# Gain rows in feature order, a second residual turned token tile by token tile, and squares per half at the end

**Profiler page.** The page is one execution under the profiler, slowest core; times in us unless marked ns, Lnnn a source line. Parts: engine busy times, 40 slices in busy tenths (PEclk is TensorE's granted clock), DMA queues, the critical chain, the costliest instruction groups (busy, mean ns, idle before and its releaser), DMA issues.

```text
span 1855.2 us, 23532 instructions
## 1 busy us (share of the span) xinstructions
PE 1797.0 (97%) x8834; PEld 1447.2 (78%) x8834; DVE 1227.7 (66%) x1773; ACT 705.7 (38%) x934; POOL 174.6 (9%) x45
## 2 busy tenths in 40 slices
PE   7999999999999999999999999799989999999998
PEld 7895788888887997788888887687656778888886
DVE  5357787867867446878778688764676465454556
ACT  5323442433324413443333233437576432222222
POOL 0000000000000000000000000000120233344331
PEclk9999999999999999999999999799989999999999
DMA  6330333333342242233333433323200213222321
GB/s 261 114 114 23 136 114 136 113 136 113 118 151 71 91 137 69 81 119 118 119 129 113 137 130 117 133 79 137 80 1 2 88 48 108 96 90 90 104 100 68
DMA packets 29199, 194.23 MB, mean 105 GB/s; under 512 B 3664, under 2 KB 4048, under 8 KB 6864
## 3 DMA queue, kind: packets, MB, share of 16 engines
q1 hardware_dynamic: 22752, 156.77, 24.0%
q10 hardware_dynamic: 6384, 36.58, 6.0%
HBM read 187.04 MB, written 2.11 MB: 102 GB/s over the span
## 4 chain that ended last, share of the span: by engine, by line
PE 86%; DVE 6%; issue 4%; ACT 3%; DMA 1%; DVEq 0%; SPq 0%; ACTq 0%; PEldq 0%
PE ps L475 27%; PE ps L476 26%; PE ps L477 26%; DMA raw<-in_weights 1%; PE ps L628 1%; PE ps L640 1%; DVE pb L2146 1%; PE ps L886 0%; DVE yg L2178 0%; ACT wh L1044 0%; PE ps L555 0%; PE ps L612 0%; DMA x<-in_xin 0%; DVE k L1771 0%; PE ps L959 0%
## 5 line engine op out<-in xcount | busy, mean ns | idle before, releaser
L475 PE MATMUL ps<-xh,wh 128*128 128x512 f32 x1440 | 571.0, 397 | 15.9 <-DVE xl L1627 9.7
L476 PE MATMUL ps<-xl,wh 128*128 128x512 f32 x1440 | 563.0, 391 | 0.0
L477 PE MATMUL ps<-xh,wl 128*128 128x512 f32 x1440 | 562.6, 391 | 0.0
L1044 ACT ACTIVATE wh<-raw 128x2048 fp32r<-128x2048 f32 x144 | 275.4, 1914 | 447.0 <-DMA raw<-in_weights 446.2
L475 PEld LDWEIGHTS ps<-xh,wh 128*128 128x128 f32 x1440 | 272.0, 189 | 79.5 <-issue 22.0
L447 POOL TENSOR_TENSOR wl<-raw,wh 128x2048 fp32r<-128x2048 f32 x36 | 165.9, 4609 | 1636.6 <-ACT wh L1044 1636.6
L1665 DVE TENSOR_TENSOR wl<-raw,wh 128x2048 fp32r<-128x2048 f32 x108 | 246.9, 2286 | 107.4 <-ACT wh L1044 107.3
L476 PEld LDWEIGHTS ps<-xl,wh 128*128 128x128 f32 x1440 | 272.0, 189 | 57.4 <-issue 2.4
L477 PEld LDWEIGHTS ps<-xh,wl 128*128 128x128 f32 x1440 | 271.7, 189 | 57.3
L2241 DVE TENSOR_TENSOR ymix<-ymix,ps 128x512 f32<-128x512 f32 x112 | 74.3, 683 | 142.4 <-PE ps L477 138.8
L1255 ACT ACTIVATE cv<-upb,prm 128x512 f32<-128x512 f32 x88 | 67.0, 809 | 253.6 <-DVE upb L1857 253.6
(11 more groups left out here) (293 smaller groups left out, 2225.4 us busy)
## 6 DMA issues: line engine op xcount, KB each, us to landing
raw<-in_weights SPq DMA_DIRECT2D x144, 1024.0 KB, 4.8
adab<-in_ada ACTq DMA_DIRECT2D x22, 1024.0 KB, 4.8
t<-in_cst ACTq DMA_DIRECT2D x1, 3200.0 KB, 11.8
turned<-q ACTq DMA_DIRECT2D x8, 256.0 KB, 4.2
turned<-k ACTq DMA_DIRECT2D x8, 256.0 KB, 4.2
adab_tail<-in_ada ACTq DMA_DIRECT2D x2, 1024.0 KB, 9.3
out_y<-x SPq DMA_DIRECT2D x8, 256.0 KB, 2.0
raw<-in_weights SPq DMA_DIRECT2D x2, 512.0 KB, 6.8
```

The lines of the kernel that those rows point to most:

```text
L475: pe.matmul(out, w_hi, m_hi, start=start, stop=False)
L476: pe.matmul(out, w_hi, m_lo, start=False, stop=False)
L477: return pe.matmul(out, w_lo, m_hi, start=False, stop=stop)
L1044: act.activation(wh[:, s, :], raw[:, s, :], ACT.Copy).then_inc(hi_made, 1)
```

**Timings so far.**

| what | before |
|---|---|
| time, median of 3 runs | 1855.75 us (1854.77 to 1856.05) |
| profiled execution: its own time, its span | 1856.96 us, 1855.2 us |
| busy share of the span: TensorE, VectorE, ScalarE | 97%, 66%, 38% |
| mean granted TensorE clock | 0.987 |
| last matmul of the out-projection: start, length | 1479.82 us, 0.39 us |
| VectorE's first operation behind the turn (`nt`) starts | 1491.68 us |
| first matmul of the second MLP starts | 1494.12 us |
| last matmul of the kernel: start, length | 1846.28 us, 0.39 us |
| read of `g3row` issued (`over_partitions`) | 1327.80 us |
| write of a row to landing, median | 6.4 us |

**Reference program.**

```python
def second_block(x, c, ...):
    sh1, sc1, g1, sh2, sc2, g2 = jnp.split(silu(c) @ ada_w + ada_b, 6, axis=-1)
    y = hybrid_mixer(modulate(rms_norm_2(x, pre_norm_mix), sh1, sc1), ...)   # ends in "@ w_out"
    x = x + (1.0 + g1) * rms_norm_2(y, post_norm_mix)                        # first residual
    h = modulate(rms_norm_2(x, pre_norm_mlp), sh2, sc2)
    y = jnp.square(relu(h @ w_ff1)) @ w_ff2                                  # 1024 -> 4096 -> 1024
    return x + (1.0 + g2) * rms_norm_2(y, post_norm_mlp)                     # last residual
```

**Change tried.** The gain rows are written to DRAM in feature order, so the two multiplications that use them, `y_gained` and `last_out`, read and write plain runs of 512 elements. The write of a row itself goes with 4-byte elements. TensorE turns token tiles 0 and 1 in the first six banks as their diagonals come, then in the last two, then tile 2 in all eight, then tile 3. At the end ScalarE takes the squares of each half by itself; VectorE turns the first half's sum into a bias (`* 1/D + EPS`) for the root.

```diff
--- before.py
+++ after.py
@@ -959,17 +959,19 @@
                 return pe.matmul(ps[:, kt, tokens(t)], x[:, NT * (kt // 4) + t, (kt % 4) * P:(kt % 4 + 1) * P], rstd[:, tokens(t)],
                                  start=True, stop=True)
 
-            pe.wait_ge(yg_ready, 4)
-            pe.wait_ge(ysq_ready, 4)
-            for t in range(3):
+            def turned_over(kts, ts):
+
+                for kt in kts:
+                    pe.wait_ge(yg_ready, max(kt, 3) + 1)
+                    for t in ts:
+                        turn_x2(kt, t)
+
+            for t in range(2):
                 pe.wait_ge(r2_diag, t + 1)
-                for kt in range(4):
-                    turn_x2(kt, t)
-            for kt in range(4, KT):
-                pe.wait_ge(yg_ready, kt + 1)
-                pe.wait_ge(ysq_ready, kt + 1)
-                for t in range(3):
-                    turn_x2(kt, t)
+                turned_over((0, 1, 2, 3, 4, 5), (t,))
+            turned_over((6, 7), (0, 1))
+            pe.wait_ge(r2_diag, 3)
+            turned_over(range(KT), (2,))
             pe.wait_ge(r2_diag, 4)
             for kt in range(KT):
                 turn_x2(kt, 3).then_inc(xt_done, 1)
@@ -1068,7 +1070,7 @@
 
             def flatten(n):
 
-                act.dma_start(rows[n, :].rearrange("(p k) -> p k", k=KT), gains[:, n, :]).then_inc(row_moved, 16)
+                act.dma_start(rows[n, :].rearrange("(k p) -> p k", p=P), gains[:, n, :], allow_slow_non_contiguous=True).then_inc(row_moved, 16)
 
             def over_partitions(row, n):
 
@@ -1561,10 +1563,13 @@
                     used(n + 1)
                     after(n + 1)
             for t in range(NT):
+                past(act, y2_added, KT * (NG2 - 2) + 2 * t + 1)
+                act.activation(sqb2[:, 0, :], ymix[:, 2 * t, :], ACT.Square, accum_out=tn[:, 0, t:t + 1]).then_inc(ysq_ready, 1)
                 past(act, y2_added, KT * (NG2 - 2) + 2 * t + 2)
-                act.activation(sqb2[:, :, :], ymix[:, 2 * t:2 * t + 2, :], ACT.Square, accum_out=tn[:, 1, 4 + t:5 + t]).then_inc(ysq_ready, 1)
-                act.wait_ge(ysq_ready, KT + t + 1)
-                act.activation(tn[:, 2, 4 + t:5 + t], tn[:, 1, 4 + t:5 + t], ACT.Sqrt, bias=eps[:, :], scale=1.0 / D).then_inc(ysd_ready, 1)
+                act.activation(sqb2[:, 1, :], ymix[:, 2 * t + 1, :], ACT.Square, accum_out=tn[:, 1, 4 + t:5 + t]).then_inc(ysq_ready, 1)
+                act.wait_ge(ysq_ready, KT + 2 * t + 2)
+                act.wait_ge(y_part, 1 + t + 1)
+                act.activation(tn[:, 2, 4 + t:5 + t], tn[:, 1, 4 + t:5 + t], ACT.Sqrt, bias=tn[:, 0, 4 + t:5 + t], scale=1.0 / D).then_inc(ysd_ready, 1)
 
 
         @block.vector
@@ -2164,18 +2169,10 @@
                 weigh(U)
             attention_norm()
 
-            def by_tile(t):
-
-                return t.rearrange("p (k c) -> p k c", c=P)
-
-            def row_half(row, f):
-
-                return row[:, :].rearrange("p (c k) -> p k c", k=KT)[:, 4 * f:4 * f + 4, :]
-
             def y_gained(f, t):
 
                 dve.wait_ge(ysq_ready, NT * f + t + 1)
-                dve.tensor_tensor(by_tile(yg[:, NT * f + t, :]), by_tile(bank(NT * f + t)), row_half(g1row, f), ALU.mult).then_inc(yg_ready, 1)
+                dve.tensor_tensor(yg[:, NT * f + t, :], bank(NT * f + t), g1row[:, f * S:(f + 1) * S], ALU.mult).then_inc(yg_ready, 1)
 
             def residual(t):
 
@@ -2273,7 +2270,7 @@
                 dve.wait_ge(down2_done, (KT - 1) * (NG2 - 2) + o + 1)
                 dve.tensor_tensor(ymix[:, o, :], ymix[:, o, :], bank(2 + o % 4), ALU.add).then_inc(y2_added, 1)
                 past(dve, y2_added, KT * (NG2 - 2) + o + 1)
-                dve.tensor_tensor(by_tile(yg[:, o, :]), by_tile(ymix[:, o, :]), row_half(g3row, o % 2), ALU.mult).then_inc(yg_ready, 1)
+                dve.tensor_tensor(yg[:, o, :], ymix[:, o, :], g3row[:, (o % 2) * S:(o % 2 + 1) * S], ALU.mult).then_inc(yg_ready, 1)
 
             def finish_token(t):
 
@@ -2287,8 +2284,11 @@
 
             dve.wait_ge(row_moved, 64)
             for o in range(KT):
+                if o % 2 == 1:
+                    dve.wait_ge(ysq_ready, KT + o)
+                    dve.tensor_scalar(tn[:, 0, 4 + o // 2:5 + o // 2], tn[:, 0, o // 2:o // 2 + 1], 1.0 / D, EPS, ALU.mult, ALU.add).then_inc(y_part, 1)
                 last_out(o)
-                if o >= 2 and o % 2 == 0:
+                if o and o % 2 == 0:
                     finish_token(o // 2 - 1)
             finish_token(3)
```

**Predicted.** The change was taken to act in two stretches where TensorE waits for VectorE: the turn (4.8 us) and the end (2.4 us), with at most 0.5 us row-write cost. Together 7 us: 1848.7 us, range 1846.2 to 1852.0.

**Effect.** The edit hardly moved the run time (-0.21%).

| what | before | after |
|---|---|---|
| time, median of 19 runs each | 1856.05 us (1854.77 to 1857.41) | 1852.12 us (1850.56 to 1854.45) |
| ratio, after to before | | 0.9979, 95% interval 0.9972 to 0.9986 |
| profiled execution: time, span | 1856.96, 1855.2 us | 1852.12, 1850.3 us |
| first gain multiplication of the residual (`yg`) | 1470.19 us | 1468.84 us |
| first operation behind the turn (`nt`) | 1491.68 us | 1484.60 us |

The account below looks back on a forecast made before the run.

Parts of the forecast that it names:

- The multiplications by a gain row, now read without a step: VectorE's sixteen multiplications by a gain row: about 680 ns each, 0.45 to 0.5 us less for each.
- The turn: Between out-projection and second MLP: 2.7 us from fewer records plus 2.1 from an earlier third diagonal, 4.8 us in sum.
- the diagonal of the third token tile: In the turn: it comes at about 1483.8 us, where it was 1485.9, so 2.1 us earlier.
- 18 records of the turn: Behind the third diagonal: 18 records remain, 3.0 us, where 34 took 5.70 us, so 2.7 less.
- The second MLP "should hand the shift on": Second MLP, behind the turn: bound by TensorE, so it should pass on the turn's 4.8 us.
- The end: Last 24 us: 2.0 us from shorter multiplications, the rest from squaring half ahead; sum 2.4 us.
- the half done ahead: Square at the end: of 1.16 us some 0.6 is left; the small extra operation costs 0.15.
- The write of the row in single elements, "at most 0.5 us": Row write in 1,024 4-byte runs: second write's reader comes 16 us after issue, so at most 0.5 us of cost.
- the rival: Scattered row write takes about 51 us, ScalarE stands some 35 us in the attention, time about 1883 us; slower: 0.06.

**Why the prediction was half right.**

The change made the kernel 3.9 us faster (1856.05 to 1852.12 us, ratio 0.9979, interval 0.9972 to 0.9986); 7 us were forecast, to 1848.7 in a range up to 1852.0. The main part of the measured gain is the end of the kernel, 2.5 us by the profiles; 1.1 us come from the turn and the MLP. The main cause of what is missing is that GpSimd's subtraction of a weight slab now falls on the VectorE operation that the second MLP waits for. With that subtraction replaced by a fill that reads nothing, the changed kernel took 1847.0 us, 5.1 less; the same replacement in the kernel before was worth nothing that is clear of noise (ratio 0.9996, 0.9987 to 1.0005), and left turn and MLP as long as they were (361.42 us for 361.47).

- **The multiplications by a gain row, now read without a step: right.** Forecast 680 ns, measured 692, where they had taken 1,130 and 1,184.
- **The turn: right in its steps, too small.** The first operation behind the turn was to come 4.8 us earlier, 2.1 of them because the diagonal of the third token tile comes earlier and 2.7 because 18 records of the turn stand behind it, not 34 (a product leaves two). Counted from the first gain multiplication it came 5.7 us earlier (15.76 us for 21.49). The diagonal came 2.3 us earlier, and the 18 records took 2.3 us where 3.0 were forecast. The term that was mis-sized is the length of a record, taken at the 0.17 us of before. There the granted clock was 0.66 from 1485 to 1490 us; after, it was 1.00, and a record took 0.12 us. Before, TensorE had stood for each diagonal, and after it was busy with hardly a gap. That this kept the clock up is not shown: with TensorE's order of before in the changed kernel it stood 1.6 us for the third diagonal, and the turn ran at the full clock all the same.
- **The second MLP "should hand the shift on": the step that failed.** The forecast went from the turn straight to the MLP and never placed the operation between, VectorE's low part of the first activation tile (`xl`), beside what GpSimd did then. GpSimd's subtraction, 4.5 us, began when ScalarE had copied the slab, which follows ScalarE's last root and not the turn. Before, it ended at 1493.42 and `xl` started at 1493.19; after, it ran from 1485.22 to 1489.73 and `xl` was ready at 1486.10 and took 4.17 us. That gave back 3.4 us. TensorE stood 4.3 us and then worked 4.6 us at half clock, and the stretch from the first MLP matmul to ScalarE's first operation behind the first slab took 13.3 us, where it had taken 12.1: another 1.3 us. 5.73 less 3.39 less 1.27 leaves 1.07 us, and 1.06 were measured. With TensorE's old order in the turn, `xl` was ready 1.8 us later, stood 1.8 us shorter, and the time was the same (1852.3 us): the new order is absorbed whole. With the fill in place of the subtraction turn and MLP took 355.70 us, 5.8 less than before the change: the MLP does hand the shift on when nothing holds `xl`. With the subtraction cut into eight instructions `xl` took 1.08 us and the kernel 1849.5 us.
- **The end: right.** Forecast 2.4 us, 2.0 from the multiplications and 0.4 from the half done ahead; the profiles show 2.49: the last addition starts 2.0 us earlier in the stretch, and what follows it is 0.5 us shorter. With the end alone undone the stretch was 23.5 us again, where it is 21.05; the time rose by 0.9 us only, in runs that vary by 3.7 us, so the 2.5 us rest on the profiles. What each of the two changes at the end is worth alone was not run.
- **The write of the row in single elements, "at most 0.5 us": not contradicted.** It landed in 12.7 to 13.7 us instead of 3.6 to 9.1, not in the 51 us of the rival, and made the weight slabs beside it land in 9.9 us instead of 5.4. With the old write the time was 1852.5 us, so no cost in the kernel's time was shown; one below a microsecond isn't excluded.

A warning stood in the trace of before. VectorE operations of one form, two inputs both in SBUF, had a median of 0.685 us, but among those of the second MLP's low parts one took 4.81 us (`al`, the low part) and one 3.25 (`ab`, the square ahead of it), while 112 additions with one input in PSUM never took over 0.689. The longest ones stood where GpSimd was at a subtraction (a line over the whole run, then the timeline of GpSimd and of VectorE at one place):

```profile
L2233 DVE TENSOR_TENSOR al<-ab,ah x32: 678/685/4806, 1510.7 to 1827.2; 128x512 fp32r<-128x512 f32 x32
...
1788.10 4.63 POOL L447 TENSOR_TENSOR wl<-raw,wh 128x2048 fp32r<-128x2048 f32 x1 [6.31 <-ACT wh L1044]
...
1788.46 4.81 DVE L2233 TENSOR_TENSOR al<-ab,ah 128x512 fp32r<-128x512 f32 x1
```

The Trainium skill, on the page "SBUF — State Buffer", section "SBUF: two separate sides", says that VectorE and GpSimd have one port pair in common, an exclusive lock held for the whole instruction, and that a VectorE operation with two SBUF inputs contends for it only with a GpSimd operation that reads SBUF. The traces agree: `xl` took 4.17 us beside one subtraction, 1.08 beside a piece of it and 0.69 beside a fill that only writes, and `nt`, the gain and shift that VectorE applies ahead of `xl` to data in PSUM, took 0.80 us beside the subtraction.

**What to carry to other kernels.**

When work is moved earlier, lay it on the timeline of every other engine at its new place, also those that are off the chain. Look at the longest of a group of like operations, not only at the median: a form that sometimes takes six or seven times its usual length points to a partner that it must not meet. Here it paid to issue the GpSimd instruction that VectorE runs into in short pieces (2.6 us). To move it to where VectorE reads PSUM is another way, which no run here tried.

**What the runs showed of the hardware.**

- Pieces of 256 columns of GpSimd's subtraction took 6.9 us for all eight beside VectorE's work, against 4.5 for one instruction: GpSimd waits too.
- In the changed kernel the granted clock fell to 0.50 some 2 us into TensorE's stand-still of 4.3 us, and was 1.00 again 4.6 us into the MLP. With the end undone the stand-still was the same, but the clock fell a microsecond after the matmuls had begun. Where TensorE stood 0.8 us (the fill) or 1.2 us (the eight pieces), the clock stayed full there.
- From the first MLP matmul to ScalarE's first operation behind the first slab it took 12.1 us at the full clock (before, and with the fill), and 12.5, 12.8, 13.3 and 13.8 us in the four profiles in which 2.9, 3.4, 4.6 and 5.5 us of it ran at half clock. With the eight pieces it took 13.0 us at the full clock; there each of the first four `xl` took 1.0 to 1.1 us.
- A DMA of 4 KB in 1,024 single elements delayed two DMAs of 1 MB by 4.5 us at the median. Packets of the queue rose by 1,792 for the two writes, that is 2 x (1,024 - 128): one for each element, where it had been one for each run of eight. The Trainium skill says as much on the page "DMA: Bandwidth & Descriptors", section "Rules for kernel authors": a last dimension with a step becomes one descriptor for each element.
